# Sample attention with the query as the held operand: scores in rows of heads, softmax in two halves, values from two queues

### Which function is being tuned?

```python
def nsa_sample(a_q, a_kv, a_gate, pool_kc, pool_vc, pool_ks, pool_vs, win_k, win_v, page_table, ...):
    # q: 8 heads of 64 in 2 groups; 16 pages of 128 past rows for each sequence
    kc = compress(full_rows(pool_kc, kcr), ...)       # 127 compressed rows from 2048
    vc = compress(full_rows(pool_vc, vcr), ...)
    o_cmp, p_grp = cmp_attend(q, kc, vc, q_pos)       # softmax over compressed rows
    tok = block_tokens(select_blocks(p_grp, q_pos, PAST_LEN + Q))   # the 16 best of 33 blocks of 64
    kg = gather_paged(pool_ks, ksr, page_table, tok)
    vg = gather_paged(pool_vs, vsr, page_table, tok)
    o_sel = gathered_attend(q, kg, vg, tok, q_pos)    # softmax over selected rows
    o_win = band_attend(q, kw, vw, q_pos, ...)        # softmax over a window of 512
    return combine_branches(a_gate, o_cmp, o_sel, o_win), ...   # gated sum of the three
# then: merged = sum over branches of sigmoid(gate) * (branch @ w_branch); x += merged @ w_out; feed-forward
```

### What does the change do?

The padded query of a sequence (32 columns, of which 8 are its heads) becomes the held operand, and four pages of keys, 512 columns, the moving one; the four column groups of the array take four pages each, and the four sequences of a half accumulate into the same bank, each in its own rows. Softmax then runs along the free axis for a half of the sequences (4 sequences, 8 heads) at once: the first half's steps are placed in the loop's iterations 4 to 7, the second half's behind it, between gate products and values. Weights are transposed by TensorE before the products with the values, which also use four column groups. Three gate products of the merge (AHEAD = 3) are made in the sample phase instead of one. The new token's rows take the place of one masked row instead of products of their own. The 16 value pages of a sequence are requested by two queues, 8 each; the window's values are requested within the loop. The diff, cut to its core:

```diff
+AHEAD = 3
...
         plan("early", [8, 4] * 16)
-        plan("merge", [8, 4] * 8)
+        plan("gates", [8] * AHEAD)
+        plan("merge", [4] * AHEAD + [8, 4] * (8 - AHEAD))
         plan("out", [8] * 8)
...
-            for pg in (range(0, 6), range(6, 11), range(11, NPAGE))[lane]:
+            for pg in range(lane * 8, lane * 8 + 8):
...
+                def weights_t(hf):
+                    pe.wait_ge(*at("c_prob", hf))
+                    for i in range(4):
+                        ins = nc.tensor.transpose(PS[:, 1 + hf, i * 128:(i + 1) * 128], SM[:, i * 128:(i + 1) * 128], id128)
+                    ins = nc.tensor.transpose(PS[:, 5, 320:448], SW, id128)
+                    ins = nc.tensor.transpose(PS[:, 5, 448:480], PCg[0:32, :], id128[0:32, 0:32])
+                    ins.then_inc(*step("pe", "c_t_ps", hf))
...
+                def values(b):
+                    hf, bank_ = b // 4, 3 + b % 2
+                    if b % 4 == 0:
+                        pe.wait_ge(*at("c_pt", hf))
+                        pe.wait_ge(*at("c_ptw", hf))
                     if b >= 2:
+                        pe.wait_ge(*at("s_o", b - 2))
+                    for lane in range(2):
+                        pe.wait_ge(*at("pages_v", b, lane))
+                    pe.wait_ge(*at("new_w", b))
+                    for i in range(4):
+                        for c in range(4):
+                            nc.tensor.matmul(PS[32 * c:32 * c + 32, bank_, 0:128], PT[hf][:, i * 128 + 32 * c:i * 128 + 32 * c + 32],
+                                             VP[b % NV][:, 4 * c + i, :], start=i == 0, stop=False)
+                    for c in range(3, -1, -1):
+                        nc.tensor.matmul(PS[32 * c:32 * c + 32, bank_, 0:128], PTw[hf][:, 32 * c:32 * c + 32], VPw[b][:, c, :],
+                                         start=False, stop=c > 0)
+                    ins = nc.tensor.matmul(PS[0:32, bank_, 0:128], PTw[hf][:, 128:160], VCs[:, b, :], start=False, stop=True)
+                    ins.then_inc(*step("pe", "s_pv", b))
...
+                at_a = {5: pattern, 6: max_rows, 7: weights_t}
+                at_b = {5: rank, 6: max_columns}
+                at_c = {5: mask, 6: sums}
...
+                    hf = b // 4
+                    for c in range(4):
+                        ins = nc.tensor.matmul(PS[32 * c:32 * c + 32, 1 + hf, :], QZ[:, b, :], p_[:, 4 * c:4 * c + 4, 2, :],
+                                               start=b % 4 == 0, stop=b % 4 == 3)
+                    pe.wait_ge(*at("s_new_k", b))
+                    for c in range(4):
+                        ins = nc.tensor.matmul(PS[32 * c:32 * c + 32, 3 + 4 * hf, 0:128], QZ[:, b, :], WIN[b % 2][:, c * 128:(c + 1) * 128],
+                                               start=b % 4 == 0, stop=b % 4 == 3)
+                    ins.then_inc(*step("pe", "s_sc_ps", b))
+                    pe.wait_ge(*at("s_x", b))
+                    if b >= 1:
+                        pe.wait_ge(*at("s_hid_parts", b - 1))
+                    for kv in range(2):
+                        for j in range(2):
                             for g in range(2):
+                                n = g * 128 + j
+                                ins = nc.tensor.matmul(PS[64 * g:64 * g + 64, 4, kv * 128 + 1:kv * 128 + 128], id128[:, 64 * j:64 * j + 64],
+                                                       HALVES[b % 2][kv][:, n:n + 127], start=j == 0, stop=j == 1)
+                    ins.then_inc(*step("pe", "s_hc_ps", b))
+                    if b >= 1:
+                        cmp_scores(b - 1)
...
+                gate_part(0, range(0, 4))
+                compressed(NS - 1)
+                gate_part(0, range(4, 8))
+                cmp_scores(NS - 1)
+                gate_part(1, range(0, 4))
+                pattern(1)
+                gate_part(1, range(4, 6))
+                rank(1)
+                gate_part(1, range(6, 8))
+                values(0)
+                mask(1)
+                values(1)
+                heads(0)
+                values(2)
+                heads(1)
+                max_rows(1)
+                values(3)
+                heads(2)
+                max_columns(1)
+                heads(3)
+                gate_part(2, range(0, 2))
+                sums(1)
+                gate_part(2, range(2, 5))
+                weights_t(1)
+                gate_part(2, range(5, 8))
+                for b in range(4, NS):
+                    values(b)
+                    if b > 4:
+                        heads(b - 1)
+                heads(NS - 1)
...
-                        for pg in range(NPAGE):
-                            ins = nc.tensor.matmul(PS[:, 2, pg * 8:pg * 8 + 8], p_[:, pg, 2, :], QD[:, b, :], start=True, stop=True)
...
-                softmax("sel")
-                softmax("win")
-
-                product(pe, start["merge"], 0, XN)
...
-                for b in range(3, NS):
-                    value_pages(act, b, 2)
...
+                def exp_all(hf):
+                    act.wait_ge(*at("c_nb2", hf))
+                    nc.scalar.activation(SM, SM, ACT.Exp, bias=NB2[:, 0:1], scale=SCALE, accum_out=SUM2[:, 0:1]).then_inc(*step("act"))
+                    nc.scalar.activation(SW, win_ps(hf), ACT.Exp, bias=NB2[:, 1:2], scale=SCALE,
+                                         accum_out=SUM2[:, 1:2]).then_inc(*step("act", "c_exp2", hf))
...
+                def masked(hf):
+                    v.wait_ge(*at("c_mask_ps", hf))
+                    nc.vector.tensor_copy(MSK, PS[:, 5, 100:108]).then_inc(*step("dve"))
+                    nc.vector.memset(SM[:, 512:513], NEG).then_inc(*step("dve"))
+                    v.wait_ge(*so_far("dve"))
+                    nc.vector.tensor_tensor(v3(SM[:, 0:512], 8), v3(sel_ps(hf), 8), MSK.unsqueeze(2).broadcast_to([128, 8, 64]),
+                                            ALU.add).then_inc(*step("dve"))
+                    nc.vector.tensor_copy(SM[0:32, 512:513], cmp_ps(hf)[:, 0:1]).then_inc(*step("dve"))
+                    v.wait_ge(*so_far("dve"))
+                    nc.vector.tensor_reduce(MX2[:, 0:1], SM, AX.X, ALU.max).then_inc(*step("dve"))
+                    nc.vector.tensor_reduce(MX2[:, 1:2], win_ps(hf), AX.X, ALU.max).then_inc(*step("dve", "c_max", hf))
...
                 for b in range(NS):
                     key_pages(sp, b, 0)
                     if b == 0:
-                        for g in range(start["early"], start["merge"]):
+                        for g in range(start["early"], start["gates"]):
                             weights_in(g)
                         sp.wait_ge(sem("phase_left"), 4 * 4)
-                for g in range(start["merge"], start["merge"] + RING):
+                    if b == 2:
+                        sp.wait_ge(*at("qd"))
+                    if b >= 2:
+                        for x in range(b - 2, b - 1 if b < NS - 1 else NS):
+                            sp.dma_start(VPw[x], io["win_v"][:, x]).then_inc(*moved("windows_v", x, lane=x))
+                for g in range(start["gates"], start["gates"] + RING):
                     weights_in(g)
                 for b in range(NS):
                     value_pages(sp, b, 0)
-                    if b == 0:
-                        sp.wait_ge(*at("qd"))
-                        sp.wait_ge(*at("s_kvc_ps", NS - 1))
-                    sp.dma_start(VPw[b], io["win_v"][:, b]).then_inc(*moved("windows_v", b, lane=b % NV))
 
```

More of the change, by code:

```diff
@@ L83, in constants @@
     return np.ascontiguousarray(np.concatenate(out, 1).astype(np.float32)), cols
[L86 to L91, removed]
 PRM = {}
@@ L1541, in build @@
         a = KEEP
-        NSLOT = 23
         WIN = [Qr[:, i * 512:(i + 1) * 512] for i in range(2)]
-        HIDS = take(512)
-        HID, HSGs = HIDS[:, 0:256], HIDS[:, 256:512]
+        HID, HSGs = take(256), take(256)
         KCs = take(128)
[L1547 to L1553, removed]
-        spent = w1d.rearrange("p kv j l h -> p (kv j l h)")
[L1555 to L1563, removed]
+        QZr = take(288)
+        QZ = QZr[:, 0:256].rearrange("p (b n) -> p b n", b=NS)
+        W2B = take(256).rearrange("p (k n) -> p k n", k=2)
+        SM, SW = take(513), take(128)
+        EC, PCg = take(128), take(128)
+        G24D = take(192)
+        GATE = take(6)
+        RANK, RSEL = take(NBLK), take(NBLK)
+        TOP8, PGRP, MSK = take(8), take(8), take(8)
+        NBC, SUMC, RCC = take(1), take(1), take(1)
+        MX2, NB2, SUM2, RC2 = take(2), take(2), take(2), take(2)
+        M2 = take(32)
+        NVW = take(256)
+        GATED = [take(TOK) for _ in range(AHEAD)]
+        spent = w1d.rearrange("p kv j l h -> p (kv j l h)")
+        VCs = spent[:, 0:1024].rearrange("p (b f) -> p b f", b=NS)
+        PT = [spent[:, 1024 + x * 512:1536 + x * 512] for x in range(2)]
+        PTw = [spent[:, 2048 + x * 160:2208 + x * 160] for x in range(2)]
+        OH = [spent[:, 2368 + x * 128:2496 + x * 128] for x in range(2)]
```

(233 more changed lines are left out.)

286 lines of the change are left out of this document (103 added, 183 removed).

### What did one profiled run look like?

One profiled execution on the slowest core, in us unless ns is written; L12 is line 12 of the kernel. 1 busy time (PEld: TensorE's weight loads), 2 busy tenths in 40 slices (PEclk: granted clock), 3 DMA queues, 4 the chain that ended last, 5 costly groups with the idle time before them and its releaser, 6 DMA issues.

```text
span 1772.8 us, 26473 instructions
## 1 busy us (share of the span) xinstructions
PE 1577.5 (89%) x11104; PEld 1305.5 (74%) x11104; DVE 682.0 (38%) x1114; ACT 292.4 (16%) x577; POOL 87.4 (5%) x160
## 2 busy tenths in 40 slices
PE   4996699997888698999998997699988999999993
PEld 3874499886666487777767886478877888888883
DVE  3226855335556503433441102301127545554222
ACT  1013101111321001334431011000011111110000
POOL 0000000000000102000002223000000000000000
PEclk9996799998989596999999786799999999999997
DMA  4220000110211247211105563332222222212301
GB/s 152 72 83 25 25 26 16 40 49 16 72 62 36 77 163 156 67 54 54 48 25 167 184 212 121 111 123 78 84 72 80 95 74 93 96 48 99 121 10 49
DMA packets 57082, 143.35 MB, mean 81 GB/s; under 512 B 12050, under 2 KB 31587, under 8 KB 52835
## 3 DMA queue, kind: packets, MB, share of 16 engines
q1 hardware_dynamic: 36722, 97.01, 16.8%
q0 software_dynamic: 14480, 42.02, 7.7%
q10 hardware_dynamic: 5760, 2.62, 0.5%
HBM read 134.11 MB, written 11.65 MB: 82 GB/s over the span
## 4 chain that ended last, share of the span: by engine, by line
PE 84%; DVE 12%; ACT 1%; issue 1%; DMA 1%; POOL 0%; DVEq 0%; SPq 0%; ACTq 0%; POOLq 0%
PE PS L1982 22%; PE PS L238 20%; PE PS L228 11%; PE PS L1627 4%; PE PS L1234 3%; PE PS L1655 2%; PE PS L1713 2%; PE PS L1379 1%; PE PS L254 1%; PE PS L1374 1%; PE PS L1342 1%; PE PS L524 1%; PE PS L536 1%; PE PS L537 1%; PE PS L989 1%
## 5 line engine op out<-in xcount | busy, mean ns | idle before, releaser
L238 PE MATMUL PS<-xyr 128*128 128x260 f32 x1184 | 268.0, 389 | 4.0 <-DVE arena L825 2.5
L238 PEld LDWEIGHTS PS<-xyr 128*128 128x128 f32 x1184 | 228.7, 194 | 40.6 <-DVE arena L825 2.9
L228 PE MATMUL PS<-xyr 128*128 128x260 f32 x896 | 215.3, 393 | 11.0 <-DVE xyr L301 5.8
L228 PEld LDWEIGHTS PS<-xyr 128*128 128x128 f32 x896 | 169.4, 194 | 48.1 <-DVE xyr L301 6.6
L1982 PE MATMUL PS<-arena 128*128 128x260 f32 x638 | 145.1, 383 | 1.5 <-DVE arena L2140 1.3
L1982 PEld LDWEIGHTS PS<-arena 128*128 128x128 f32 x638 | 120.9, 190 | 21.5 <-DVE arena L2140 1.7
L1982 PE MATMUL PS<-xyr 128*128 128x260 f32 x512 | 119.2, 382 | 0.0
L1982 PE MATMUL PS<-arena,xyr 128*128 128x260 f32 x484 | 110.3, 382 | 0.0
L1982 PEld LDWEIGHTS PS<-xyr 128*128 128x128 f32 x512 | 97.3, 190 | 14.9
L1982 PEld LDWEIGHTS PS<-arena,xyr 128*128 128x128 f32 x484 | 92.0, 190 | 14.1
L238 PE MATMUL PS<-arena,xyr 128*128 128x260 f32 x384 | 87.4, 388 | 2.2 <-DVE arena L1920 1.6
(11 more groups left out here) (478 smaller groups left out, 2190.9 us busy)
## 6 DMA issues: line engine op xcount, KB each, us to landing
xyr<-in_w SPq DMA_DIRECT2D x73, 512.0 KB, 3.5
xyr<-in_w_up SPq DMA_DIRECT2D x22, 1024.0 KB, 4.9
arena<-in_pages SPq DMA_DIRECT2D x64, 192.0 KB, 3.6
arena<-in_pages POOLq DMA_DIRECT2D x64, 192.0 KB, 3.8
xyr<-in_w_down SPq DMA_DIRECT2D x10, 704.0 KB, 8.0
xyr<-in_w SPq DMA_DIRECT2D x24, 256.0 KB, 2.7
arena<-in_w_down SPq DMA_DIRECT2D x6, 704.0 KB, 6.0
arena<-in_x POOLq DMA_DIRECT2D x2, 2080.0 KB, 8.6
```

The source lines that it names most:

```text
L228: ins = nc.tensor.matmul(PS[:, 2 * bank + half, 0:HALF], weight(g, k), XN[:, k, half * HALF:(half + 1) * HALF], start=k == 0, stop=k == KT ...
L238: ins = nc.tensor.matmul(PS[:, 2 * bank + half, 0:HALF], weight(g, k), src[:, k0 + k, half * HALF:(half + 1) * HALF], start=first and k == ...
```

### How fast was the old version?

| | before |
|---|---|
| time, median of 3 | 1775.79 us |
| profiled execution: its own time / its span | 1774.47 us / 1772.8 us |
| TensorE busy | 1577.5 us (89%) |
| VectorE busy | 682.0 us (38%) |
| ScalarE busy | 292.4 us (16%) |
| chain that ended last | PE 84%, DVE 12%, ACT 1%, issue 1%, DMA 1% |
| 945 to 1186 us: TensorE busy, granted clock, moved | 204.54 of 241 us, 0.78, 157 GB/s |
| 1186 to 1264 us: TensorE busy, granted clock, moved | 77.44 of 78 us, 0.99, 101 GB/s |

### Faster or slower?

Run time went down by 4.9%.

| | before | after |
|---|---|---|
| time, median | 1775.19 us | 1688.26 us (1687.93 to 1690.99) |
| ratio after / before | | 0.9514, 95% interval 0.9497 to 0.953 |
| profiled execution: its own time / its span | 1774.47 / 1772.8 us | 1688.53 / 1686.9 us |
| TensorE busy | 1577.5 us (89%) | 1495.6 us (89%) |
| sample stage ends, merge begins | 1184.42 us | 1116.80 us |

What follows compares the result with a forecast made beforehand. It took TensorE to bound the old sample stage and value-page issue to end the new one: 69 us from the stage plus 17.6 us of gate products, 87 us off 1775.8 us, gives 1689 us, range 1665 to 1720 us.

Steps and rivals of the forecast that it cites:

- The loop: Sample stage's loop: page scores 1.3 us, an iteration 13 us instead of 17.4 us, running from 942 us to about 1052 us.
- The prediction's remark: Sample loop: a faster clock gains little, since pages take about as long; no size given.
- groups run side by side: Page scores: column groups overlap, read from halves products at 0.53 ns a column against 1.07 ns of full products.
- The end of the stage: Sample stage's end: two queues issue 64 value pages each, 73 us from 1036 us; stage ends near 1115 us.
- The merge: Merge after the sample stage: two of its gate products, 17.6 us, move into the stage.
- the two terms: Sample stage ending 69 us sooner, and 17.6 us of gate products moved out of the merge.
- The way to slower: Sample stage and merge: groups run serially, second half's softmax stalls TensorE, merge starves for weights; 1782 us, chance 0.03 slower.

### Why was the prediction right?

**The main cause.** The kernel became 86.9 us faster (1775.19 to 1688.26). With the column groups, the placing of the softmax and the two extra gate products all undone, it still took 1720.95 us. So 54 of the 87 us belong to what is left then: the query as the held operand with four pages streaming past it, the softmax along rows by halves that this layout allows, the setup behind the first product, another order of the steps around the compressed rows, the new token's rows without products of their own, and two queues for the value pages instead of three. The other three parts bring the last 33 us together. Undone alone they cost 15.7 (groups), 16.2 (gate products; 12 to 19 by single executions) and 17.1 us (softmax, with a gate product moved ahead of the values), 49 in all, more than they are worth together, because each alone runs into the value pages or their buffers.

Where the 54 us lie was read from the traces; no run takes these parts one from another. Before against the kernel with the three undone: the first product of the loop starts 5.9 us earlier (948.2 to 942.3 us), the eight iterations take 115 instead of 139 us, the softmax and the last compressed rows 29 instead of 43 us, the values 41 instead of 46 us; less 0.5 us by which the gate product between took longer, these are the 48.9 us by which the stage ends sooner; some 5 us more lie behind the stage. The 24 us of the iterations are not cheaper page scores: without column groups these take 29.0 us in all eight, before 29.7 us. The largest share, 12.5 us, is that of the compression's products, which the change left as they were: 58.7 instead of 71.3 us, mostly 7.1 us each instead of 8.8, with the granted clock going from 0.81 to 1.00. The window's scores gave 4.7 us (7.1 instead of 11.8 us); the rest lies in the steps of the compressed rows and the waits around them.

**The loop.** The prediction put an iteration at 13 us and the loop's end at 1052 us; the last seven iterations took 12.8 us each and the loop ended at 1047 us. For the 13 us no sum was given (17.4 us less the 3.7 us of page scores plus 1.3 us would be 15.0), so how far the closeness is luck cannot be told. At the full clock TensorE needed 10.4 us. Of the other 2.4 us about 1.2 were waits for key pages, which came at 283 GB/s (8.1 us in the seven iterations), and 0.9 the lower clock of the products behind such waits (6 us in the seven). The prediction's remark that the pages take about as long, so that a faster TensorE gains little in the loop, held: without column groups TensorE's work fills an iteration of 13.7 us, and 3.3 us of work taken away by the groups shortened it by 0.9 us. Four groups side by side take 0.90 us for page scores that one after another take 3.63 us, a factor of 4.0; 1.3 us had been put. That groups run side by side had been read from the products that join the shifted halves, 0.53 ns a column in two groups against 1.07 ns of full products. Those two rows stand at different clocks (granted 1.00 and 0.81); at the full clock a full product takes 7.1 us / 32 = 222 ns, 0.87 ns a column, so the row showed a factor of 1.6 and not 2. The conclusion was right all the same. The Trainium skill, "TensorE: Matmul & The Clock Gate", section "Why this matters for your kernels", says that outputs in separate strips of 32 partitions run at the same time, with 2.38 times for three of them, from which 3.2 for four (2.38 x 4 / 3) would be an estimate; the trace here shows 4.0.

**The end of the stage.** The prediction had the value pages, issued one by one by two queues, set it at 1115 us; it came at 1116.8 us. With the same bytes in half as many transfers (each fetching two neighbouring pages of the pool, which leaves out part of the sequence's own) the kernel took 1655.1 us and the stage ended at 1087.4 us, so the mechanism is shown. From the loop's end to the stage's end TensorE then took 40.5 us (1046.9 to 1087.4), where the prediction had put some 45 for it alone. The agreement to 2 us is luck in part: the issue began 4 us sooner than put (1032 for 1036), lasted 74 us for 73, and the last page landed 5.9 us after its issue instead of some 2. The 1.137 us put for one page is the interval of an undisturbed issue; the stretch from which it was worked out, 1068.14 to 1102.15 us, holds 29 intervals with its pauses, 1.17 us each, and the change showed 1.18 us. SyncE had just begun a 1 MB transfer of feed-forward weights at 1104.3 us and further weights behind it; that these delayed the page was not tried by itself. The Trainium skill, "Trainium Kernel Development and Optimization", section "Key Constraints", says that all queues feed the same 16 DMA engines and that more queues save only issue time; here the issue time was what counted, with the engines 39% busy at 115 GB/s.

**The merge.** This term was mis-sized: 17.6 us were put for two gate products out of the merge, by the 8.8 us that the one behind the softmax took. Up to the feed-forward the merge became 15.1 us shorter; at full clock such a product takes 7.2 us, 8.8 us was the one that followed the gaps of the softmax, a stretch in which the granted clock was 0.50, and while it ran the clock was 0.81. The span behind the merge was 3.2 us shorter, which had not been foreseen and was not explained; it is 3.0 us shorter with the three parts undone too. The stage ended 67.6 us sooner, where 69 had been put: 67.6 + 15.1 + 3.2 = 85.9 us, the difference of the two spans, against 69 + 17.6 = 86.6 us. That the sum came out within 1 us is luck: the two terms were 4 us too large together, and the 3.2 us behind the merge made up for most of it.

**The way to slower.** Groups that do not overlap, a softmax that stalls TensorE at each step and a merge starved of weights were named for 1782 us, a figure for which no rows had been given. Giving up the groups cost 15.7 us and the bare softmax 17.1 us, since the stage's end hung on the pages; all three parts undone left 1721 us. The merge's first 65.1 us ran as one row of products, without a wait for weights.

### What carries over to other kernels?

Before crediting a part of a change, look for the limit that hides it: the column groups were worth 16 us while single-page transfers set the end of the stage, and 40 us once two pages went in one (a probe of the limit: the second page was the pool's neighbour, not the sequence's own). Many small transfers with addresses from a table are to be counted as issues times the interval of one (64 times 1.18 us on the slower queue here), beside their bytes. Moving independent products into a stage that waits on transfers paid about their full length here (two products of 7.2 us brought 13 us between the traced spans, 16 us by the medians); what it pays once the waits are gone was not tried. And a layout can pay in another place than the one it was made for: the turned operands left the page scores as long as they were until column groups came in, while the products beside them ran at a higher clock, for a reason that the runs leave open.

### What did the runs show of the hardware?

The granted clock fell although TensorE was hardly idle. In the loop before, with page scores of 8 columns for each full load of weights, TensorE showed busy 62.0 of 65 us at a clock of 0.81, a mean between 1.2 and 2.4 GHz; with 512 columns streaming past a held query of the same 128 columns it was busy 64.8 of 65 us at 1.00. Two falls there were looked at, and neither came behind a gap. From 977.8 to 994.9 us TensorE worked without one; the clock rose from 0.50 to 1.00 at about 983 us, during the compression's products of 256 columns, and was back at 0.50 at about 993 us, during the scores of 8 columns and before the wait at 994.9 us, and it had fallen in the same way at about 976 us, before the wait at 976.7 us. What in these scores lowers it is open: no run varied the columns alone. Later, in the changed kernel, with real gaps for value pages, it was 0.58, and the last values took 1.94 us where they take 1.08 us at the full clock.

Doubling a transfer cost the queue little: GpSimd needed (1106.39 - 1032.20) / 63 = 1.18 us from issue to issue with one page and (1076.3 - 1033.9) / 31 = 1.37 us with two, pauses included.
